# Wider products for the values and output gates of the input projection

### Which function is being tuned?

```python
xn = rmsnorm(x, norm_mix)
z = xn @ w_in
gq, gk, gv, gg, glr, sq, sk, sv, gate_a, gate_b = jnp.split(z, splits, axis=-1)
...
o_a, s_new = gla_chunked(gq * DK**-0.5, gk, gv, log_a, gla_s0)
o_a = rmsnorm(o_a, gla_norm) * jax.nn.silu(gg)
...
merged = sigmoid(gate_a) * (o_a @ w_branch_a) + sigmoid(gate_b) * (o_b @ w_branch_b)
h = x + merged @ w_out
h = h + peer_ffn(rmsnorm(h, norm_ffn), ...)   # per token 8 heads x 16 expert rows of u and of v
```

### What does the change do?

Values and output gates are no longer projected in chunks of 256 columns over the whole contraction but in chunks of 512 columns over half of it; a chunk still has 1 MB. The first chunk of a pair (`opens`) adds its four slices into the three tiles' PSUM banks and leaves the sums open; the second (`closes`) adds the other four, and then each tile is taken out of PSUM in one piece of 512 columns. The two halves of one pair therefore have one item per tile instead of two. The estimated time of such an item is 2.5 us instead of 2.7 us, which also moves the places of what follows. The ninth tile's values and gates go through one staging buffer of 512 columns in place of three of 256. The host packs the weights to match.

```diff
@@ -99,7 +99,17 @@
 TOKEN_KINDS = {"v": 0, "gg": D}
 FEATURE_KINDS = {"gq": 0, "gk": 4, "sq": 8, "ga": 16, "gb": 24}
 CHUNKS = 1 + len(KINDS)
+PAIR = 2 * WIDTH
 BLOCK = 3 * P
+
+
+def opens(c):
+
+    return c > 0 and KINDS[c - 1] in TOKEN_KINDS and (c - 1 - KINDS.index(KINDS[c - 1])) % 2 == 0
+
+
+def closes(c):
+    return c > 0 and KINDS[c - 1] in TOKEN_KINDS and not opens(c)
 
 
 class Span:
@@ -124,9 +134,14 @@
             self.item_x.append(x), self.item_us.append(4.1)
             x += 4.1
         self.decay_x = x + 2.0
-        for kind in KINDS:
+        self.open_x = {}
+        for c, kind in enumerate(KINDS, 1):
             self.chunk_item.append(len(self.item_x))
-            per, us = (count, 2.7) if kind in TOKEN_KINDS else (2 * self.blocks, 4.1)
+            if opens(c):
+                self.open_x[c] = [x + 2.5 * i for i in range(count)]
+                x += 2.5 * count
+                continue
+            per, us = (count, 2.5) if closes(c) else (2 * self.blocks, 4.1)
             for i in range(per):
                 self.item_x.append(x), self.item_us.append(us)
                 x += us
@@ -149,6 +164,17 @@
 
     def last_item(self, c):
         return self.item0 + self.chunk_item[c + 1] - 1
+
+    def parts_before(self, c):
+
+        return (SPLITS - 1) * (CHUNKS * self.index + c) + self.index * len(self.open_x) + sum(opens(n) for n in range(c))
+
+    def last_x(self, c):
+
+        if opens(c):
+            return self.open_x[c][-1], 2.5
+        last = self.chunk_item[c + 1] - 1
+        return self.item_x[last], self.item_us[last]
 
 
 def merged(*streams):
...
@@ -654,11 +683,21 @@
             return early_ps if g.index == 0 else late_ps
 
         def chunk_view(buffer, c):
+            if opens(c) or closes(c):
+                return buffer[:, 0:KT * WIDTH].rearrange("p (k n) -> p k n", k=KT // 2)
             width = SMALL if c == 0 else WIDTH
             return buffer[:, 0:KT * width].rearrange("p (k n) -> p k n", k=KT)
 
         def quarter(buffer, c, part):
-            return chunk_view(buffer, c)[:, 2 * part:2 * part + 2, :]
+            step = 1 if opens(c) or closes(c) else 2
+            return chunk_view(buffer, c)[:, step * part:step * (part + 1), :]
+
+        def chunk_used(eng, g, c):
+
+            if opens(c):
+                eng.wait_ge(part_used, g.parts_before(c) + SPLITS)
+            else:
+                eng.wait_ge(m_done, g.last_item(c) + 1)
 
         def x_at(g, i):
             return g.at(1.0 + 4.0 * i)
@@ -679,12 +718,12 @@
 
         def project_weights(sp, g, r):
             for c in range(CHUNKS):
-                yield g.at(0.5) if c < 2 else g.at(g.item_x[g.chunk_item[c - 1] - 1] + 4.5)
+                yield g.at(0.5) if c < 2 else g.at(g.last_x(c - 2)[0] + 4.5)
                 q = CHUNKS * g.index + c
                 if c < 2 and g.index:
                     after_feed(sp, g.index)
                 if c >= 2:
-                    sp.wait_ge(m_done, g.last_item(c - 2) + 1)
+                    chunk_used(sp, g, c - 2)
                 if c == 0:
                     sp.dma_start(r.w[q % 2][:, :], i_("w_small").rearrange("p k n -> p (k n)")).then_inc(w_in[q % 2], 16)
                 else:
@@ -718,12 +757,15 @@
             for c, kind in enumerate(KINDS):
                 nth = c - KINDS.index(kind)
                 if kind in TOKEN_KINDS:
-                    col = TOKEN_KINDS[kind] + nth * WIDTH
+                    if opens(c + 1):
+                        continue
+                    col = TOKEN_KINDS[kind] + (nth - 1) * WIDTH
                     for i in range(g.count):
                         yield out_at(n)
                         row = (g.first + i) * P
                         if not held(g, kind, i):
-                            put(n, z_tok[row:row + P, col:col + WIDTH], stage(n, WIDTH))
+                            sp.wait_ge(staged, g.item0 + n + 1)
+                            sp.dma_start(z_tok[row:row + P, col:col + PAIR], r.last_stage[:, :]).then_inc(tok_stored, 16)
                         n += 1
                 else:
                     for half in range(2):
...
@@ -789,9 +833,9 @@
                     if part == 0:
                         act.wait_ge(w_in[q % 2], 16 * (q // 2 + 1))
                     if c and part < SPLITS - 1:
-                        act.wait_ge(part_used, (SPLITS - 1) * (q - 1) + part + 1)
+                        act.wait_ge(part_used, g.parts_before(c - 1) + part + 1)
                     elif c:
-                        act.wait_ge(m_done, g.last_item(c - 1) + 1)
+                        chunk_used(act, g, c - 1)
                     act.activation(quarter(r.wh, c, part), quarter(r.w[q % 2], c, part), ACT.Copy).then_inc(wh_ready, 1)
 
         def project_take(act, g, r):
@@ -823,15 +867,21 @@
             for c, kind in enumerate(KINDS):
                 func = {"gg": ACT.Silu, "ga": ACT.Sigmoid, "gb": ACT.Sigmoid}.get(kind, ACT.Copy)
                 nth = c - KINDS.index(kind)
+                if opens(c + 1):
+                    continue
                 for i in range(g.count if kind in TOKEN_KINDS else 2 * g.blocks):
                     yield take_at(n)
+                    item = g.item0 + n
                     if held(g, kind, i):
-                        item = g.item0 + n
                         act.wait_ge(m_done, item + 1)
-                        act.activation(hold[:, TOKEN_KINDS[kind] // D, i, nth * WIDTH:(nth + 1) * WIDTH],
-                                       ps_of(g)[item % 3][:, 0:WIDTH], func).then_inc(staged, 1)
+                        act.activation(hold[:, TOKEN_KINDS[kind] // D, i, (nth - 1) * WIDTH:(nth + 1) * WIDTH],
+                                       ps_of(g)[item % 3][:, 0:PAIR], func).then_inc(staged, 1)
+                    elif kind in TOKEN_KINDS:
+                        act.wait_ge(m_done, item + 1)
+                        wait(act, tok_stored, 16 * (2 * (TOKEN_KINDS[kind] // D) + nth // 2))
+                        act.activation(r.last_stage[:, :], ps_of(g)[item % 3][:, 0:PAIR], func).then_inc(staged, 1)
                     else:
-                        take(n, WIDTH if kind in TOKEN_KINDS else BLOCK, func, QSCALE if kind == "gq" else 1.0)
+                        take(n, BLOCK, func, QSCALE if kind == "gq" else 1.0)
                     n += 1
 
         def project_decay_act(act, g, r):
@@ -914,55 +964,63 @@
 
         def project_products(pe, g, r):
 
-            def product(n, c, width, lhs, rhs, first, last_of_chunk):
+            def parts(n, c, width, lhs, rhs, k0, first, last_of_chunk):
 
                 item, q = g.item0 + n, CHUNKS * g.index + c
-                wait(pe, staged, item - 2)
+                if k0 == 0:
+                    wait(pe, staged, item - 2)
                 out = ps_of(g)[item % 3][:, 0:width]
-                for k in range(KT):
-                    if first and k % 2 == 0:
-                        pe.wait_ge(wl_ready, SPLITS * q + k // 2 + 1)
-                    pe.matmul(out, lhs[0][:, k, :], rhs[0][:, k, :], start=(k == 0), stop=False)
-                    pe.matmul(out, lhs[0][:, k, :], rhs[1][:, k, :], start=False, stop=False)
-                    last = pe.matmul(out, lhs[1][:, k, :], rhs[0][:, k, :], start=False, stop=(k == KT - 1))
+                count = KT // 2 if opens(c) or closes(c) else KT
+                step = count // SPLITS
+                for j in range(count):
+                    k = k0 + j
+                    if first and j % step == 0:
+                        pe.wait_ge(wl_ready, SPLITS * q + j // step + 1)
+                    pe.matmul(out, lhs[0](j), rhs[0](j), start=(k == 0), stop=False)
+                    pe.matmul(out, lhs[0](j), rhs[1](j), start=False, stop=False)
+                    last = pe.matmul(out, lhs[1](j), rhs[0](j), start=False, stop=(k == KT - 1))
                     if k == KT - 1:
                         last.then_inc(m_done, 1)
-                    elif last_of_chunk and k % 2:
+                    elif last_of_chunk and j % step == step - 1:
                         last.then_inc(part_used, 1)
 
-            def rows(start, width):
-                return [half[:, :, start:start + width] for half in (r.xh, r.xl)]
+            def rows(start, width, k0=0):
+                return [lambda j, half=half: half[:, k0 + j, start:start + width] for half in (r.xh, r.xl)]
 
             def weights(c, start, width):
                 q = CHUNKS * g.index + c
-                return [chunk_view(half, c)[:, :, start:start + width] for half in (r.wh, r.wl[q % 2])]
+                return [lambda j, half=half: chunk_view(half, c)[:, j, start:start + width] for half in (r.wh, r.wl[q % 2])]
 
             n = 0
             for i in range(g.count):
                 yield g.at(g.item_x[n])
                 pe.wait_ge(xl_ready, 2 * (g.tiles0 + i + 1))
-                product(n, 0, 2 * KV, rows(i * P, P), weights(0, RANK, 2 * KV), i == 0, False)
```

(42 more changed lines are left out.)

### What does the profiler show before the change?

How to read it: one execution, slowest core, us unless ns; L and a number is a source line. 1 busy time by engine, 2 the same in 40 slices (tenths; PEclk the granted TensorE clock), 3 DMA queues, 4 the chain that set the end, 5 groups by cost and what they waited for, 6 DMA issues and landing times.

```text
span 3924.3 us, 40038 instructions
## 1 busy us (share of the span) xinstructions
PE 3008.3 (77%) x14004; PEld 1670.0 (43%) x14004; DVE 2342.9 (60%) x5917; ACT 831.9 (21%) x1969; POOL 2214.5 (56%) x2188
## 2 busy tenths in 40 slices
PE   7998778599777798789967768688966665666667
PEld 7987567478533345467743323235510000001111
DVE  3333788566587554577657757456466666666540
ACT  5474401243245201133224301000100000000000
POOL 0000455555466655566556757566777777776775
PEclk9999789799877899899987867798977777777999
DMA  3535799899999999999999999999999999999999
GB/s 139 182 131 199 238 366 410 318 395 411 398 383 363 394 409 391 340 400 411 412 382 375 404 349 395 384 409 412 412 402 409 409 409 407 408 402 377 409 410 350
DMA packets 434609, 1433.14 MB, mean 365 GB/s; under 512 B 50664, under 2 KB 119848, under 8 KB 414040
## 3 DMA queue, kind: packets, MB, share of 16 engines
q0 software_dynamic: 313344, 1140.99, 74.1%
q1 hardware_dynamic: 121064, 289.60, 20.0%
HBM read 1375.43 MB, written 56.16 MB: 365 GB/s over the span
## 4 chain that ended last, share of the span: by engine, by line
PE 34%; DMA 31%; POOL 14%; DVE 8%; issue 7%; ACT 4%; SPq 2%; ACTq 0%; POOLq 0%; DVEq 0%; PEldq 0%
DMA e_v_rows<-in_v,e_expT 21%; PE e_o_ps L2343 7%; POOL e_v_rows L2033 7%; POOL e_u_rows L2023 6%; PE X L1900 5%; DVE e_u_rows L2259 4%; PE X L1865 3%; DMA jb_w<-in_w_big 2%; PE X L925 2%; DMA e_u_rows<-in_u,e_expert 1%; PE X L927 1%; PE X L926 1%; PE X L1882 1%; DMA n_st<-in_state 1%; DVE jb_wl L879 1%
## 5 line engine op out<-in xcount | busy, mean ns | idle before, releaser
L2023 POOL DMA_INDIRECT e_u_rows<-in_u,e_expert x1024 | 1067.6, 1043 | 1013.4 <-DVE e_expert L2176 394.8
L2343 PE MATMUL e_o_ps<-e_v_rows,e_zw 128*32 128x512 f32 x4352 | 1194.6, 747 | 521.6 <-DMA e_v_rows<-in_v,e_expT 508.4
L2033 POOL DMA_INDIRECT e_v_rows<-in_v,e_expT x1088 | 1082.8, 995 | 659.5 <-PE e_o_ps L2343 381.7
L2259 DVE CUSTOM_DVE_ANT_0 e_u_rows<-e_u_rows,X 128x1024 f32<-128x1024 f32 x674 | 818.5, 1215 | 386.5 <-DMA e_u_rows<-in_u,e_expert 256.9
L2343 PEld LDWEIGHTS e_o_ps<-e_v_rows,e_zw 128*32 128x32 f32 x4352 | 200.7, 123 | 1392.9 <-DMA e_v_rows<-in_v,e_expT 1065.4
L2259 DVE CUSTOM_DVE_ANT_0 e_u_rows<-e_u_rows,e_xn 128x1024 f32<-128x1024 f32 x414 | 502.4, 1217 | 138.0 <-DMA e_u_rows<-in_u,e_expert 137.6
L1865 PE MATMUL X<-m_hold,f_ring 128*128 128x384 f32 (+1 forms) x768 | 234.2, 462 | 39.6 <-DMA f_ring<-in_w_feed 33.1
L879 DVE TENSOR_TENSOR jb_wl<-jb_w,jb_wh 128x512 fp32r<-128x512 f32 (+1 forms) x200 | 132.3, 689 | 175.0 <-ACT jb_wh L795 171.1
L1900 PE MATMUL X<-m_hold,f_ring 128*128 128x384 f32 (+1 forms) x768 | 231.3, 455 | 0.7 <-issue 0.7
L925 PE MATMUL X<-jb_xh,jb_wh 128*128 128x384 f32 x544 | 191.1, 351 | 16.4 <-DVE jb_wl L879 16.0
L1865 PEld LDWEIGHTS X<-m_hold,f_ring 128*128 128x128 f32 x768 | 146.1, 194 | 130.7 <-DMA f_ring<-in_w_feed 33.5
(11 more groups left out here) (314 smaller groups left out, 4299.3 us busy)
## 6 DMA issues: line engine op xcount, KB each, us to landing
f_ring<-in_w_feed SPq DMA_DIRECT2D x60, 1024.0 KB, 8.5
jb_w<-in_w_big SPq DMA_DIRECT2D x48, 1024.0 KB, 8.2
ja_w<-in_w_big SPq DMA_DIRECT2D x24, 1024.0 KB, 5.0
a_ring<-in_w_feed SPq DMA_DIRECT2D x20, 1024.0 KB, 6.0
e_v_rows<-in_v,e_expT POOLq DMA_INDIRECT x1088, 10.4
e_u_rows<-in_u,e_expert POOLq DMA_INDIRECT x1024, 10.8
z_feat<-jb_stage SPq DMA_DIRECT2D x64, 192.0 KB, 7.1
e_sc<-scores SPq DMA_DIRECT2D x35, 256.0 KB, 6.5
```

The source lines that it names most:

```text
L2023: pool.indirect_dma_start(u_ring[:, count % U_RING, :], None, u_dram, bass.IndirectOffsetOnAxis(ap=index, axis=0)).then_inc(u_got[count % ...
L2033: pool.indirect_dma_start(v_ring[:, count % V_RING, :], None, v_dram, bass.IndirectOffsetOnAxis(ap=expT[:, t % 2, n:n + 1], axis=0)).then_ ...
L2259: dve.tensor_tensor_reduce(u_ring[:, count % U_RING, :], u_ring[:, count % U_RING, :], rows, 1.0, 0.0, ALU.mult, ALU.add, dots[:, t % 2, h ...
L2343: last = pe.matmul(o_ps[32 * j:32 * (j + 1), cols], zw[:, part % 2, j, hot_col:hot_col + 32], v_ring[:, (first + j) % V_RING, cols], start ...
```

### How fast was the old version?

| | before |
|---|---|
| median of 3 runs | 3925.44 us (3922.82 to 3931.14) |
| span of the profiled execution | 3924.3 us |
| busy: TensorE products | 3008.3 us (77%) |
| busy: TensorE weight loads | 1670.0 us (43%) |
| busy: VectorE | 2342.9 us (60%) |
| busy: ScalarE | 831.9 us (21%) |
| busy: GpSimd | 2214.5 us (56%) |
| moved by DMA | 1433.14 MB, mean 365 GB/s |

### What did the forecast say?

It took TensorE to set the pace in the first projection and bytes to bound the second and third. Savings of 3.6 us and 1.5 us made 5 us: 3920 us, in 8 of 10 cases 3905 to 3933 us.

### Faster or slower?

The edit hardly moved the run time (+0.42%).

| | before | after |
|---|---|---|
| median | 3924.28 us (9 runs, 3916.60 to 3931.14) | 3939.10 us (9 runs, 3927.01 to 3953.45) |
| ratio | | 1.0042, 95% interval 1.0027 to 1.0058 |
| span of the profiled execution | 3924.3 us | 3939.4 us |
| busy: TensorE products | 3008.3 us | 3009.2 us |
| busy: TensorE weight loads | 1670.0 us | 1621.3 us |

The kernel became 0.42% slower. The same bytes went more slowly; no engine had more to do.

A forecast was written before the change was run, and what follows sets the result against it.

The forecast's parts named there:

- a pair of products saves about 0.012 us: In each projection, 288 pairs of 256-column products become 512-column ones starting 0.227 us apart: 3.6 us each, 11 us in all.
- the first projection lies on the path to the end: First projection, before the gathers begin: its whole saving of 3.6 us was to shorten the kernel.
- the DMA engines are full in the second and third projection: Second and third projections: bound by bytes, so most of their 7 us is given back and 1.5 us counted.
- the forecast 5 us: Whole kernel: the summed saving over the three projections, giving 3920 us.
- the other side: Whole kernel: slower by over 0.2%, chance 0.14; its strongest way was 10 us lost, giving 3935 us.
- the strongest way to a slower kernel: Open sums and places recomputed with 2.5 us: TensorE meets evictions or late weights, gathers interleave worse; 10 us lost, 3935 us.
- The half that blamed open sums and late evictions: Projections: three sums stay open over two chunks and TensorE runs into evictions; part of the 10 us loss, not sized separately.

The follow-up runs named there:

- a run that lost nothing there: Changed kernel with wide products and 2.5 us per item, but the later work put back to its old places in the plan: 3916.09 us, ratio 0.9991.
- the three moved places: Wide products, later work at old places, except one projection shorter in the plan: first (first mixer also 2.4 us earlier) 3923.84 us, second 3922.65 us, third 3928.48 us.

### Why was the prediction wrong?

The main cause of the measured outcome: the change also shortened the estimated time of a value or gate item from 2.7 to 2.5 us, and by that moved the mixers and merges of later tiles earlier in every engine's program, by 5.0 us (behind the second projection) and 6.0 us (behind the third) against the gathers of expert rows. With that constant alone, and the products of before, the kernel took 3948.5 us (1.0072 of before); with the wide products and the old constant it took 3923.0 us (1.0005).

How the places cost time is read from the traces. Behind the second projection, TensorE's waits move from gathered rows (8.9 to 1.3 us in 120 us) to mixer products whose operands aren't ready (18.6 to 26.7 us); from 1095 to 1145 us its mean granted clock is 0.59 instead of 0.83, and GpSimd waits 9.0 instead of 0.6 us for slots that VectorE frees. In about these 50 us the gathers of u rows fall from 1.2 to 11.8 us behind, and from 1030 to 1260 us the DMA rate is 350 instead of 372 GB/s. How much of this the waits cost and how much the lower clock stays open. Behind the third projection, TensorE stands 17.4 instead of 5.4 us for a transfer of the sample's state, VectorE 28.9 us for TensorE, and GpSimd 22.6 us for VectorE; from 2300 to 2400 us the rate is 336 instead of 397 GB/s.

- That a pair of products saves about 0.012 us, and so 3.6 us a projection, was mis-sized. The 512-column products start 0.233 us apart, not 0.227 us, and against two of 0.12 us that is 0.0067 us for each of 288 pairs, 1.9 us a projection. I had carried the difference between 256 and 384 columns (54 ns) on to 512 in a straight line.
- That the first projection lies on the path to the end and brings its 3.6 us there did not come true, neither in the change nor with the old constant. In the change its last product started 2.0 us later than before (291.60 against 289.63 us) and the first gather 1.5 us later (399.22 against 397.69 us); with the wide products and 2.7 us for an item the two came at 291.51 and 399.50 us. With the wide products at 2.5 us, but the first projection's old end and the first mixer's old place in the plan, they came at 280.37 and 390.21 us. So an earlier first gather was to be had, but by where tile 0's mixer stands among the end of the projection, and by an amount that differs from run to run: three executions with the same programs up to there had their first gather at 390.21, 392.24 and 396.72 us. Why that order matters there was not followed further.
- That the DMA engines are full in the second and third projection, so that most of the saving is given back, was right about the projections themselves: the rates hardly differ (394 and 386 GB/s from 800 to 900 us, 413 and 410 from 900 to 1000 us), and with the old constant the wide products brought nothing that can be measured (interval 0.9995 to 1.0016; the forecast 5 us would be 0.9987). But behind the projections the DMA engines were not held full by bytes alone: the rate there depends on when TensorE and VectorE free slots, and I treated it as fixed.
- The step that failed is the weight of the other side. The prediction named the recomputed places with 2.5 us for an item, and gathers interleaved worse, as the strongest way to a slower kernel, with 10 us, but gave a slower kernel a chance of only 0.14 and left it out of the sum. It came at 14.8 us (3939.1 against 3924.3 us). With the narrow products the same constant cost 27.7 us (3948.5 against 3920.9 us); the intervals of the two ratios just overlap, and whether the wide ones lose less there is left open. The half that blamed open sums and late evictions is not borne out: with the old constant those sums stay open just as long, at 1.0005 of before.

The trace of before held the warning: products of 256 columns start 0.12 us apart, so an item of 24 took 2.88 us, while the plan said 2.7 us. The change lowered the estimate by 0.2 us and the duration by 0.08 us.

The Trainium skill, page "TensorE: Matmul & The Clock Gate", section "Back-to-back issue gap", gives about 131 ns for each 512-column product in a stream of weight loads and products, and 216 ns for one alone. Here, at a granted clock of 1.00, the measured 233 ns decides: it is far from the first figure and 8% above the second.

### What carries over to other kernels?

Where a program's order is laid out from estimated durations, a change of an estimate is a change of the whole kernel's order behind it: test it apart from the change that it came with, by giving the later work its old places. Where an engine's program serves both a ring of transfers and a chain of dependent steps, moving the chain earlier can starve the ring, even by a few us: here both TensorE and VectorE stood at steps of the chain while slots of the ring waited for them. Look at what every engine that frees a slot waits for, and at whether the ring's rows were already there. Look also in windows as short as the loss: over 230 us the granted clock looked alike (0.73 in the change, 0.74 in a run that lost nothing there), over the 50 us of the loss it did not (0.59 and 0.89). A DMA share near 1 does not mean that the rate is fixed: shares of 0.99 and 0.95 were 372 and 350 GB/s here, and the gathers fell 12.5 us further behind.

### What did the runs show that I had not expected?

- The distance between products does not grow quite in a straight line with their columns: 0.120, 0.173 and 0.233 us for 256, 384 and 512, that is 0.053 us for the first 128 more and 0.060 us for the next. The durations of single ones are 282, 336 and about 392 ns.
- The costs of the three moved places add up nearly: 7.7, 6.6 and 12.4 us apart, 23.0 us together, each known to some us.
- The change made the time less steady: its runs spread over 26 us (3927.01 to 3953.45), those of the kernel before over 15 us.
